# A hybrid decoder block on eight cores: index keys ahead of the keys, row norms in two steps, first rows in another order, a down projection over 512 columns

## The edit

Four parts. First, `xnorm` keeps only the ACT part, and the DVE part becomes a step of its own, `xscale`; a written list (`begin`) sets where each stands, so that in stage 0 the list has X(t), T(t+1) and S(t+2) in one step: T finds its scale made a step earlier. The first value units stand ahead of X(2). Second, the index keys come ahead of the keys, and `kdup`, `wsplit`, `spread`, `signs`, the tables and the skew move with them into the stretch of the keys; the skew is cut in two halves of 24 DMAs. Some buffers move, so that the index weights no longer share memory with the tables. Third, in the second norm `xscale` of the tile before stands between (6,tt) and (7,tt), and there are three buffers for the result instead of two. Fourth, the down projection has 512 columns a matmul: half as many matmuls, in blocks of 8, 8 and 6 slices of 512 columns (before 16 and 6 of 256), half as many additions on DVE, and one weight DMA where there were two.

```diff
+    bl['ki'] = o.block('w_ki', 0, 80)
     bl['k'] = [o.block('w_in', 4 + b, 256) for b in range(4)]
-    bl['ki'] = o.block('w_ki', 0, 80)
...
-    order = [(0, 0), (1, 0), (2, 0), (3, 0), (0, 1), (1, 1), (2, 1), (3, 1), (4, 0), (4, 1), (5, 0), (5, 1),
...
-    before = {0: 1, 1: 2, 2: 3, 6: 4, 8: 5, 14: 6, 18: 7, 21: 8}
...
+    begin = 'X1 0,0 1,0 S2 0,1 1,1 T2 X2 S3 2,0 2,1 T3 0,2 X3 S4 1,2 2,2 3,0 T4 3,1 X4 S5 3,2 4,0 T5 S6 4,1'
+    for t in range(5, 16):
+        begin += ' X%d %d,2 %d,0 T%d S%d %d,1' % (t, t - 1, t, t + 1, t + 2, t)
+    begin += ' 15,2'
...
+                if n in (4, 6, 8, 10):
+                    d.add(0.9, lambda n=n: spread((n - 4) // 4, n // 2 % 2))
+                if n == 12:
+                    d.add(0, lambda: o.add('signs'))
+                if n >= 12:
+                    for a in parts[(n - 12) * 8 // 5:(n - 11) * 8 // 5]:
+                        d.add(0.2, lambda a=a: table_part(*a))
+                if n == 24:
+                    d.add(0, lambda: o.add('skew', 0))
+    d.add(0, lambda: (o.add('skew', 1), o.add('smat', 7, 0), o.add('smat', 6, 0)))
...
             tm(d, 'o', (b, tt), ob[b], 256)
+            if b == 6 and tt >= 1:
+                d.add(0, lambda tt=tt: o.add('xscale', 16 + tt - 1))
             if b == 6 and tt >= 2:
                 d.add(0.5, lambda tt=tt: t2(tt - 2))
         d.add(0, lambda tt=tt: n2(tt))
+    d.add(0, lambda: o.add('xscale', 23))
...
-        for dblk in range(8):
-            for f0, nf in ((0, 16), (16, 6)):
-                blk = o.block('w_down', dblk, 256, row0=(fp * 22 + f0) * 128, K=nf)
+        for dblk in range(4):
+            for f0, nf in ((0, 8), (8, 8), (16, 6)):
+                blk = o.block('w_down', dblk, 512, row0=(fp * 22 + f0) * 128, K=nf)
...
-                        ins = e.matmul(psb[tt][:, 0:256], aT[:, f0 + c, tt * 128:(tt + 1) * 128], slot[:, c, 0:256],
+                        ins = e.matmul(psb[tt], aT[:, f0 + c, tt * 128:(tt + 1) * 128], slot[:, c, :],
...
                 elif kind == 'skew':
...
-                        q.wait_ge(H['F%d' % i], 64)
...
+                        q.wait_ge(H['F%d' % i], 32 * (q_ + 1))
...
                 elif kind == 'kdup':
-                    q.wait_ge(H['normed'], 36)
+                    q.wait_ge(H['normed'], 4)
```

More of the change, by code:

```diff
@@ L282, in plan_stage0 @@
     xstep(0)
+    xscale(0)
     xstep(1)
+    xscale(1)
     xtr(0)
     tiles = [(CHUNK_OF[t // 4], t % 4) for t in range(16)]
-    order = [(0, 0), (1, 0), (2, 0), (3, 0), (0, 1), (1, 1), (2, 1), (3, 1), (4, 0), (4, 1), (5, 0), (5, 1),
-             (0, 2), (1, 2), (2, 2), (3, 2), (4, 2), (5, 2), (6, 0), (6, 1), (6, 2), (7, 0), (7, 1), (7, 2)]
-    order += [(t, b) for t in range(8, 16) for b in range(3)]
-    before = {0: 1, 1: 2, 2: 3, 6: 4, 8: 5, 14: 6, 18: 7, 21: 8}
[L290 to L301, removed]
+    begin = 'X1 0,0 1,0 S2 0,1 1,1 T2 X2 S3 2,0 2,1 T3 0,2 X3 S4 1,2 2,2 3,0 T4 3,1 X4 S5 3,2 4,0 T5 S6 4,1'
+    for t in range(5, 16):
+        begin += ' X%d %d,2 %d,0 T%d S%d %d,1' % (t, t - 1, t, t + 1, t + 2, t)
+    begin += ' 15,2'
+    for what in begin.split():
+        if what[0] in 'STX':
+            step, t = {'S': xstep, 'T': xscale, 'X': xtr}[what[0]], int(what[1:])
+            if t < 16:
+                d.add(0.5 if what[0] == 'X' else 0, lambda step=step, t=t: step(t))
+            if what == 'T14':
+                d.add(0, lambda: o.add('table_loads'))
+        else:
+            t, b = (int(i) for i in what.split(','))
+            tm(d, 'v', (b,) + tiles[t], bl['v'][b], 256)
     for t, (hx, i) in enumerate(tiles):
@@ L310, in table_part @@
         o.opens(bank, 'e1')
[L311 to L328, removed]
     def spread(n, a):
@@ L333, in spread, with k_done @@
         o.opens(bank, 'wmask')
-    d.add(0, lambda: o.add('kdup'))
+    for hx in CHUNK_OF:
+        fm(d, 'ki', (hx,), bl['ki'])
+    def k_done(u):
+        o.at['k_mm'] = u.n + 1
+    parts = [(q, h, p) for q in range(2) for h in range(8) for p in range(2)]
+    for b in range(4):
+        for cc in range(2):
+            for i, hx in enumerate(CHUNK_OF):
+                fm(d, 'k', (b, cc, hx), bl['k'][b], after=k_done)
+                n = (2 * b + cc) * 4 + i
+                if n == 1:
+                    d.add(0, lambda: (o.add('kdup'), o.add('wsplit')))
+                if n in (4, 6, 8, 10):
[8 more added lines that the diff above has]
+    d.add(0, lambda: (o.add('skew', 1), o.add('smat', 7, 0), o.add('smat', 6, 0)))
+    for b in range(4):
+        for cc in range(2):
+            fm(d, 'q', (b, cc, 1), bl['q1'][b])
     for b in range(4):
@@ L1009, in build @@
         h2T = [R(95.5 + 16 * n, 16 * KB, BF16, "p (c t) -> p c t", c=16) for n in range(2)]
-        xn2 = [R(179.5 + 4 * i, 4 * KB) for i in range(2)]
+        xn2 = [R(179.5 + 4 * i, 4 * KB) for i in range(3)]
         aT = R(127.5, 44 * KB, BF16, "p (f t) -> p f t", f=22)
@@ L1347, in scalar_engine @@
                     if n == 0:
-                        q.wait_ge(H['absw'], 1)
+                        for i in range(4):
+                            q.wait_ge(H['F%d' % i], 64)
                     c0 = 16 * (2 * b + cc)
@@ L1412, in vector_engine @@
                     n = u.p[0]
-                    for i in range(4):
-                        q.wait_ge(H['F%d' % i], 64)
-                    q.wait_ge(H['table'], 32)
+                    q.wait_ge(H['n_xn'], 16)
                     q.wait_ge(H['mm'], u.n + 1)
```

58 lines of the change are left out of this document (30 added, 28 removed).

## The computation

```python
h = _rmsnorm(x, norm1_g)                      # rows of 2048
q, k, v, q_i, k_i, w_i, u_b, v_b, g_a, g_b = _split_cols(h @ w_in)
q, k = _rmsnorm(q per head), _rmsnorm(k per head);  k_i = _rmsnorm(k_i)
# indexer: I[t,s] = sum_h w[t,h] relu(q_idx[t,h] . k_idx[s]), causal, top 256 keys of each row
# attention over those keys, with a T5 bias by distance
out_a = _sparse_attention(q, k, v, q_i, k_i, w_i, rel_bias)
out_b = _chunked_sgu(gelu(u_b), gelu(v_b), w_spatial, b_spatial, sgu_norm_g)
merged = sigmoid(g_a) * (out_a @ w_proj_a) + sigmoid(g_b) * (out_b @ w_proj_b)
x = x + merged @ w_out
h = _rmsnorm(x, norm2_g)
x = x + (silu(h @ w_ffn_gate) * (h @ w_ffn_up)) @ w_ffn_down    # 5632 hidden columns
```

## Where the time went without the edit

| | us |
|---|---|
| median of 3 executions | 2156.89 (2154.19 to 2158.86) |
| the profiled execution, its own time | 2153.31 |
| its span on the slowest core (core 2) | 2151.7 |
| spans of the eight cores | 2140.1 to 2151.7 |
| PE busy | 2047.8 (95%) |
| DVE busy, ACT busy | 725.1 (34%), 599.8 (28%) |

### Profiler output for the unedited kernel

How to read it: one execution, slowest core, us unless ns; L and a number is a source line. 1 busy time by engine, 2 the same in 40 slices (tenths; PEclk the granted TensorE clock), 3 DMA queues, 4 the chain that set the end, 5 groups by cost and what they waited for, 6 DMA issues and landing times.

```text
span 2151.7 us, 34675 instructions; the slowest of 8 cores (2140.1 to 2151.7 us)
## 1 busy us (share of the span) xinstructions
PE 2047.8 (95%) x13360; PEld 1210.2 (56%) x13510; DVE 725.1 (34%) x1396; ACT 599.8 (28%) x1053; POOL 143.1 (7%) x273
## 2 busy tenths in 40 slices
PE   3999999999999889999999899999999999999999
PEld 2885444334444444854478644444688644444888
DVE  2431123778888862026632511110111111101111
ACT  3444553778776632230000500000000000000000
POOL 0000001000000000000000000000000000000000
PEclk8999999999999999999999999999999999999999
DMA  8452139552343355835995244444334544443554
GB/s 218 141 113 45 32 69 167 110 96 67 84 94 94 94 127 138 203 61 116 249 232 119 53 73 73 73 76 79 69 69 76 94 73 75 77 79 66 113 121 114
DMA packets 80528, 221.72 MB, mean 103 GB/s; under 512 B 15408, under 2 KB 18096, under 8 KB 78064
## 3 DMA queue, kind: packets, MB, share of 16 engines
q0 software_dynamic: 38736, 137.34, 37.1%
q1 hardware_dynamic: 41632, 82.16, 11.6%
HBM read 328.20 MB, written 29.88 MB: 166 GB/s over the span
## 4 chain that ended last, share of the span: by engine, by line
PE 75%; DVE 11%; issue 4%; DMA 4%; ACT 4%; DVEq 0%; POOL 0%; ACTq 0%; SPq 0%; POOLq 0%
PE ps L1116 57%; PE ps L1127 14%; DVE arena L1506 5%; ACT arena L1266 2%; DMA arena<-w_in 2%; DVE arena L1402 1%; DVE arena L1542 1%; PE ps L1175 1%; DVE arena L1509 1%; DMA arena<-escr 1%; ACT arena L1306 1%; DMA arena<-w_out 1%; PE ps L1148 1%; DVE arena L1546 1%; DVE arena L1508 1%
## 5 line engine op out<-in xcount | busy, mean ns | idle before, releaser
L1116 PE MATMUL ps<-arena 128*128 128x512 bf16 (+2 forms) x8106 | 1557.5, 348 | 14.2 <-DMA arena<-w_out 2.1
L1116 PEld LDWEIGHTS ps<-arena 128*128 128x128 bf16 (+1 forms) x8256 | 800.4, 99 | 683.2 <-issue 35.0
L1127 PE MATMUL ps<-arena 128*128 128x256 bf16 x2816 | 307.7, 273 | 2.0 <-DVE arena L1626 2.0
L1127 PEld LDWEIGHTS ps<-arena 128*128 128x128 bf16 x2816 | 275.4, 98 | 34.8 <-issue 3.0
L1379 ACT ACTIVATE arena<-ps 128x512 f32<-128x512 f32 x88 | 52.5, 597 | 690.7 <-PE ps L1116 690.7
L1626 DVE TENSOR_TENSOR arena<-ps,arena 128x512 bf16<-128x512 f32 x88 | 60.8, 691 | 540.5 <-PE ps L1116 540.5
L1506 DVE TENSOR_SCALAR_CACHE_REDUCE arena<-arena 128x2048 bf16<-128x2048 f32 (+6 forms) x112 | 172.6, 1541 | 5.4 <-DVE arena L1509 0.3
L1306 ACT ACTIVATE arena<-ps,arena 128x512 bf16<-128x512 f32 (+1 forms) x266 | 156.6, 658 | 37.4 <-PE ps L1175 36.3
L1633 DVE TENSOR_TENSOR arena<-arena,ps 128x256 f32<-128x256 f32 x128 | 53.9, 421 | 255.2 <-PE ps L1127 255.2
L1266 ACT ACTIVATE arena<-arena 128x2048 bf16<-128x2048 f32 x24 | 45.7, 1906 | 240.0 <-DVE arena L1620 221.9
L1326 ACT ACTIVATE arena<-ps,arena 128x512 bf16<-128x512 f32 (+1 forms) x160 | 95.0, 657 | 41.3 <-PE ps L1206 41.1
(11 more groups left out here) (105 smaller groups left out, 835.8 us busy)
## 6 DMA issues: line engine op xcount, KB each, us to landing
arena<-w_in POOLq DMA_DIRECT2D x96, 512.0 KB, 8.9
arena<-w_gate POOLq DMA_DIRECT2D x44, 512.0 KB, 6.8
arena<-w_up POOLq DMA_DIRECT2D x44, 512.0 KB, 6.2
arena<-x_perm SPq DMA_DIRECT2D x16, 1024.0 KB, 7.2
gscr<-arena SPq DMA_DIRECT2D x64, 256.0 KB, 3.6
arena<-gscr SPq DMA_DIRECT2D x64, 256.0 KB, 7.4
arena<-w_down POOLq DMA_DIRECT2D x32, 512.0 KB, 7.0
arena<-x_perm SPq DMA_DIRECT2D x32, 256.0 KB, 15.6
```

Source lines behind the costliest of these rows:

```text
L1116: ins = e.matmul(out, lhs(c), rhs(c), start=(c == 0), stop=(c == u.mms - 1))
L1127: ins = e.matmul(psb[tt][:, 0:256], aT[:, f0 + c, tt * 128:(tt + 1) * 128], slot[:, c, 0:256], start=(f0 + c == 0), stop=(f0 + c == 21))
```

## Measured

Run time went down by 1.0%.

The changed kernel is faster: the ratio of its executions to those of the kernel before is 0.9895, with a 95% interval from 0.9869 to 0.9921; they took 2133.65 and 2135.95 us (mean 2134.8), the second one profiled. Three further executions are left out, because the granted clock of one die had fallen to between 0.84 and 0.91 and the time rose to between 2330 and 2411 us. The forecast of 2133.5 lies among these times; how far that is luck is said further down.

What follows compares the result with a forecast made beforehand. PE, busy 95% of the span, was taken as the bound, so gains are its waits or shorter matmuls. Stage 0's 17.2, second norm's 2.3 and down projection's 3.9 sum to 23.4: 2156.9 - 23.4 = 2133.5 us, range 2127 to 2140.

Steps and rivals of the forecast that it cites:

- Stage 0: Value units with row transposes: new order ends them at 161.8 instead of 179.0 us, gain 17.2, bounds 10.4 to 22.
- Again at the low level with (2,0): Start of stage 0: after idling, X(2) and (2,0) run at the 1.2 GHz level, 39.5 + 1.7 + 3.1 = 44.3 us.
- T(3) ends at 46.6 as before, so X(3) no longer waits: Start of stage 0: T(3) is done before PE finishes (2,1) and (0,2) at 47.8 us, removing X(3)'s 2.55 wait.
- The later steps: Stage 0, X(5) to X(15): 11 steps of 6.30 us without PE's 0.62 wait, 69.3 us in all.
- The rival that the steps keep their 0.62: Stage 0: each step still waits 0.62 because something other than the Square was last; time 2140 us, chance 0.07.
- Row loads: Rival, stage 0 steps X(6) to X(15): row-tile loads become the bound, time 2146 to 2168 us; chance 0.10.
- Keys, tables and skew: Index keys, tables and skewed copies moved into the keys' stretch: same matmuls reordered, taken as 0, bounds 0 and -12 us.
- The rival's mechanism: Keys: table stores behind 24 slanted copies on SP land late, PE stands about 12 us, time 2145.5; chance 0.10.
- The second norm: Moving the first addition out of DVE's turn cuts T to T from 6.52 to 6.18 us; gain 2.3, bounds 0 to 2.4.
- the third buffer changes nothing: Second norm: the added result buffer gains nothing, as its wait is over long before.
- And no less: Second norm: Square, Ln, Exp, T, copy, addition remain in the turn, so T to T becomes 6.18 us and no less.
- The down projection: 512-column matmuls at 0.2158 us make each half 151.9 instead of 153.88; gain 3.9 in two, bounds 3 to 4.2.

Runs made afterwards that it cites:

- e8: The changed kernel run again unaltered, as the measure for the other runs: ratio to the kernel before 0.9871, mean span -21.2 us.
- e4: The changed kernel with T(3) ahead of value unit (2,1) in the list: ratio to the kernel before 0.9872, mean span -22.3 us.
- e2: The changed kernel with the Square one row tile ahead instead of two from X(5) on: ratio to the kernel before 0.9911, mean span -13.0 us.
- e6: The changed kernel with bias tables closer together (2.5 parts a key unit) and both halves of the slanted copies within the keys: ratio to the kernel before 0.9932.
- e3: The changed kernel with the second norm in its old order, third buffer kept: ratio to the kernel before 0.9887, mean span -18.5 us.
- e7: The changed kernel with the second norm in stage 0's order (both units, then T, X, S): ratio to the kernel before 0.9814, median 2121.8 us.
- e1: The kernel before with only the down projection changed to 512 columns: ratio to the kernel before 0.9981, mean span -3.1 us.
- e5: The changed kernel with the second half of the slanted copies later in the list, behind the index queries' units: ratio to the kernel before 0.9869.

## Afterwards

### Why the prediction was right

**The total.** In the mean of the eight cores the change is worth 19.2 us in the two profiles and 21.2 in e8, where the sum said 23.4. Stage 0 gave 15.2 for 17.2; 1.2 of that is that the sum was made on core 2, whose value units ended at 179.0 where the mean of the cores is 177.8. The stretch behind it lost 2.2 that was taken at 0, attention scattered by 1.0, the down projection gave 0.4 less, and the second norm and the tail gave 0.6 and 0.7 more. So the mechanisms that the sum counts are the ones that the rows show. That the time of 2133.5 came out within 1.3 us of the mean of 2134.8 is in part luck: for the mean core the sum is 2 to 4 too large, and the slowest core, which sets the time, scatters by about 5.

**The start of stage 0** was mis-sized by +2.3: X(5) came at 65.11 where 62.8 was forecast. Two steps failed. "Again at the low level with (2,0)" held for longer: the granted clock is 0.52 from 40 to 47 us, half of full speed and so the 1.2 GHz level, and the three units took 8.07 instead of 6.6, some 1.4 of the 2.3. ((2,0) also waited 0.94 for DVE's copy of its own X(2), for which the sum had no term; but X(2) itself was earlier and shorter than forecast, 39.04 and 1.17 for 39.5 and 1.7, so that (2,0) began at 41.16, where the sum had 41.2.) "T(3) ends at 46.6 as before, so X(3) no longer waits" was wrong: in the new list T(3) stands behind the copy of (2,1), a queue that I had not read, and X(3) waited 1.19 for it. (The two steps behind gave 0.3 back.) e4 shows it: without that order the wait is gone, and X(15) comes 1.4 earlier.

**The later steps** were right in mechanism and mis-sized by -0.17 each: I took a step less its wait, 6.30, and the runs have 6.13, since a step with a wait costs 0.17 more than the wait in its row. From X(5) to the end of the value units are 97.4 where the forecast had 99.0, and these 1.6 gave back most of what the start lost: 162.5 against 161.8. The rival that the steps keep their 0.62 is refuted by the 6.13, and e2 shows that the Square's lead is the cause. Row loads did not become the bound: no step has a wait for them.

**Keys, tables and skew**, taken at 0, cost about 2, but not where the rival had it. In the keys PE works without a gap; the first copies took 19.0 to issue (forecast up to 22), and the Exp behind waited 0.4. The rival's mechanism is real, e6 has it at 7.9, but here it reached PE nowhere. What I had no term for is the stretch after: in the queries PE waits 2.2 to 2.6 for w_in on five of eight cores, a mean of 1.5 over the eight, where the kernel before had at most 0.6. (There one core waited 5.4 for kdup's DMA; kdup now goes out long before.) The rest of the 2 is in no single row.

**The second norm** was forecast at 2.3 and is 2.9. T to T came out as 6.14 where 6.18 was said, and by e3 the order is worth 2.3, as forecast. The other 0.6 is in e3 as well, with the old order: there DVE waits 2.85 for ACT in most steps, where the kernel before has 2.91 and once 3.19. Why is open, so "the third buffer changes nothing" is neither shown nor refuted. "And no less" was true for this order only: e7 has 4.38.

**The down projection** was forecast at 151.9 a half and 3.9 in all; it is 152.1 and 3.5. The tail, said to be as long as now, is 0.7 shorter in the changed kernel and as long as before in e1. A matmul over 512 columns takes 152.12/704 = 0.2161. The pitch of 0.131 that the Trainium skill ("TensorE: Matmul & The Clock Gate", Back-to-back issue gap) gives appears in no run here.

### What to carry to other kernels

When a step is split so that its first part can run ahead, write down the loop that is left (here Square, scale, copy, addition, Square), and see whether an instruction that the next turn needs stands behind the one that is being split off: in stage 0 the change opened the loop, in the second norm it only shortened it, and opening it there (e7) was worth some four times as much. Read the order of every engine that a moved instruction passes, small copies too. A later place in an engine's list is no later time, unless something that it waits for stands between the two places (e5).

### What the runs showed of the hardware that was not expected

A wait of PE costs 0.17 us more than the idle time in its row, in the steps of 6.92 (wait 0.62) and 6.81 (wait 0.51) against 6.13 without a wait.

In the two profiles of the changed kernel SP takes 16 to 20 us to issue 24 DMAs of 32 KB in the keys, where a weight load comes every 30 us, and 19 to 37 in the queries, where one comes every 7.6. So in this kernel copies beside weight loads lost time already at issue, and what stands behind such copies on SP waits for their issue: in e6 a store for the 17.2 us that 24 of them took. No run separates the loads from what else differs between the two stretches.
